# Dense parts: the first unit's up product taken from the scaled residual, with the norm applied to its result

## The edit

At the head of each dense part, the residual scaled by the gain is split into high and low parts while it is still being written, and the first unit's two steps multiply these parts (`raw_mm`) with no norm in them. Two extra token columns hold the shift, so that the same matmuls give its product with the weights: a step has 258 columns in each of two banks. The sum of squares is made beside it (the eight chunks of squares are added to two on VectorE) and is put on TensorE after the first step's last chunk. VectorE then multiplies the result of gate and up by the rsqrt, ScalarE adds the shift's gate column inside SiLU, and VectorE adds the up column and multiplies (`raw_hidden`). From the third step on, the input is the normalised residual as before. The third step has a bank of its own, the fourth waits for the first's hidden values, and the fill-in matmuls (`keep_warm`) ahead of the dense parts are gone. The order of VectorE's program in `ffn` is otherwise kept.

```diff
--- before.py
+++ after.py
...
@@ -347,6 +351,7 @@
         d_low = [split_zone(f"d_low{x}", 8 * KB * x, [SLAB]) for x in range(2)]
         d_hi = [split_zone(f"d_hi{x}", (16 + 8 * x) * KB, [SLAB]) for x in range(2)]
         w_hi = [split_zone(f"w_hi{x}", (32 + 8 * x) * KB, [SLAB]) for x in range(3)]
+        raw_hi, raw_lo = split_zone("raw_hi", 88 * KB, [KD, T + 2]), parts_at("raw_lo", [KD, T + 2], hT_at)
         h_hi, h_lo = split_zone("h_hi", 56 * KB, [KD, T]), split_zone("h_lo", 64 * KB, [KD, T])
 
         GS = (N_GROUP - 1) * P
...
@@ -503,7 +509,23 @@
 
         def place(s):
 
-            return bank[s % (2 if unit_of(s).seg == 0 else 4)]
+            seg = unit_of(s).seg
+            if seg and s == SLOTS_OF[seg][0][2] + 2:
+                return bank[4]
+            return bank[s % (2 if seg == 0 else 4)]
+
+        def raw_place(s0, x, ab):
+
+
+            return bank[(s0 + ((0, 3), (1, 2))[x][ab]) % 4][:, 0:T + 2]
+
+        def twice(v):
+
+            return v.unsqueeze(2).to_broadcast([P, KD, 2])
+
+        def shift_col(x, ab):
+
+            return tiny[:, 152 + 2 * x + ab:153 + 2 * x + ab]
 
         def next_halves(seg, r, chained):
 
@@ -747,6 +769,29 @@
                     mm(o, hi[:, cols], h_lo[:, kc, :])
                     m = mm(o, lo[:, cols], h_hi[:, kc, :])
                 return m
+
+            def raw_mm(unit, x, s0, kc):
+
+                h = unit.halves[x]
+                if kc == 0:
+                    pe.wait_ge(S["ulo_ready"], h + 1)
+                hi = w_hi[h % 3][:, :].rearrange("p (k c) -> p k c", k=KD)[:, kc, :]
+                lo = slab_low[up_slab[h][0]][:, :].rearrange("p (k c) -> p k c", k=KD)[:, kc, :]
+                for ab in range(2):
+                    o, cols = raw_place(s0, x, ab), slice(ab * P, (ab + 1) * P)
+                    mm(o, hi[:, cols], raw_hi[:, kc, :], kc == 0)
+                    mm(o, hi[:, cols], raw_lo[:, kc, :])
+                    m = mm(o, lo[:, cols], raw_hi[:, kc, :])
+                return m
+
+            def raw_norm_sum(seg):
+
+                while len(ring) % RING != 6:
+                    ring.append((None, 0))
+                ps = product("act")
+                pe.wait_ge(S["sq_sum"], seg)
+                mm(ps[:, 0:T], C("ones"), sq[:, 0, :], True)
+                mm(ps[:, 0:T], C("ones"), sq[:, 1, :]).then_inc(S["for_act"], 1)
 
             def slabs_of(unit):
 
@@ -900,23 +945,35 @@
                 members = [u for u in UNITS if u.seg == seg]
                 s0 = members[0].steps[0]
                 w("hn", KD)
-                for unit, j, s, pending in SLOTS_OF[seg][:-1]:
+                slabs_of(members[0])
+                pe.wait_ge(S["raw_split"], w("raw_split"))
+                for kc in range(KD // 2):
+                    pe.wait_ge(S["raw_split"], w("raw_split"))
+                    for x in range(2):
+                        raw_mm(members[0], x, s0, kc)
+                for x in range(2):
+                    for kc in range(KD // 2, KD):
+                        if x == 0:
+                            pe.wait_ge(S["raw_split"], w("raw_split"))
+                        m = raw_mm(members[0], x, s0, kc)
+                    m.then_inc(S["up_done"], 1)
+                    if x == 0:
+                        raw_norm_sum(seg)
+                for unit, j, s, pending in SLOTS_OF[seg][2:-1]:
                     if j == 0:
                         slabs_of(unit)
-                    if s == s0:
-                        for kc in range(KD):
-                            pe.wait_ge(S["h_split"], w("h_split"))
-                            for x in range(2):
-                                m = ffn_mm(unit, x, s + x, kc)
-                                if kc == KD - 1:
-                                    m.then_inc(S["up_done"], 1)
-                    if s <= s0 + 1:
-                        continue
+                    if s == s0 + 3:
+                        pe.wait_ge(S["gut"], s0 + 1)
                     bank_free(s, seg)
                     for kc in range(KD):
+                        if s == s0 + 2:
+                            pe.wait_ge(S["h_split"], w("h_split"))
                         m = ffn_mm(unit, j, s, kc)
                         if kc == KD - 1:
                             m.then_inc(S["up_done"], 1)
+                    if s == s0 + 3:
+                        pe.wait_ge(S["gut"], s0 + 3)
+                        ring_free(6)
                     if j:
                         down(UNITS[unit.u - 1])
                 down(members[-1])
@@ -1127,11 +1184,11 @@
 
             for l in range(LAYERS):
                 for part in range(2):
-                    norm_sum()
-                    keep_warm(6)
                     if part == 0:
                         ffn(1 + 2 * l)
                         continue
+                    norm_sum()
+                    keep_warm(6)
 
                     V = B2
                     w("hn", KD)
...
@@ -1504,6 +1559,20 @@
                 if s:
                     act.wait_ge(S["gut"], s)
                 nc.scalar.activation(act_s, place(s)[:, 0:T], ACT.Silu).then_inc(S["silu_ready"], 1)
+
+            def raw_norm(seg, gain, shift):
+
+                tables(LNEXP)
+                act.wait_ge(S["mod_ready"], seg)
+                nc.scalar.activation(raw_hi[:, :, T:T + 2], twice(shift), ACT.Copy).then_inc(S["raw_high"], 1)
+                for d in range(KD):
+                    act.wait_ge(S["x_ready"], w("x_ready"))
+                    nc.scalar.activation(raw_hi[:, d, 0:T], xT[:, d, :], ACT.Copy, scale=gain[:, d:d + 1])\
+                        .then_inc(S["raw_high"], 1)
+                for x in range(0, KD, 2):
+                    nc.scalar.activation(sq[:, x:x + 2, :], xT[:, x:x + 2, :], ACT.Square).then_inc(S["raw_sq"], 1)
+                rsqrt_of(take()[:, 0:T], rsB[:, T:2 * T], 1.0 / D, C("small", 0, 1), "rs")
+                split_h(shift=lambda j: shift[:, j:j + 1], src=sq)
 
             def moe():
 
@@ -1567,11 +1636,16 @@
                     act.wait_ge(S["down_done"], unit.u - 1)
                     nc.scalar.activation(gT_hi[b][:, j, :], gu_f[s % 2], ACT.Copy).then_inc(S["gt_hi"], 1)
 
+                def raw_silu(x):
+
+                    act.wait_ge(S["raw_gate"], w("raw_gate"))
+                    nc.scalar.activation(act_s, act_s, ACT.Silu, bias=shift_col(x, 0)).then_inc(S["silu_ready"], 1)
+
                 for unit, j, s, pending in SLOTS_OF[seg]:
                     r = s - s0
                     ahead = next_halves(seg, r, chained)
                     for x in pending:
-                        silu_of(x)
+                        raw_silu(x - s0) if x < s0 + 2 else silu_of(x)
                     if unit is None:
                         tables(LNEXP)
                     for h in ahead[:1]:
@@ -1729,8 +1803,7 @@
 
             for l in range(LAYERS):
                 V = B2
-                shift = lambda s, l=l: (lambda j: ada[:, 72 * l + 3 * s * 8 + j:72 * l + 3 * s * 8 + j + 1])
-                norm(glu_next=True, shift=shift(0))
+                raw_norm(1 + 2 * l, modg[:, l * 6, :], ada[:, 72 * l:72 * l + 8])
                 ffn(1 + 2 * l, False)
                 act.wait_ge(S["ada_step"], ada_before(2 + 2 * l))
                 for k in range(2):
...
@@ -1895,19 +1968,39 @@
                     V_.tensor_tensor(h_lo[:, j, :], hT[:, j, :], h_hi[:, j, :].bitcast(F), ALU.subtract)\
                         .then_inc(S["h_split"], 1)
 
+            def raw_shift(shift):
+
+                dve.wait_ge(S["raw_high"], w("raw_high"))
+                V_.tensor_tensor(raw_lo[:, :, T:T + 2], twice(shift), raw_hi[:, :, T:T + 2].bitcast(F),
+                                 ALU.subtract).then_inc(S["raw_split"], 1)
+
+            def raw_low(d, gain):
+
+                dve.wait_ge(S["raw_high"], w("raw_high"))
+                V_.scalar_tensor_tensor(raw_lo[:, d, 0:T], xT[:, d, :], gain[:, d:d + 1],
+                                        raw_hi[:, d, 0:T].bitcast(F), ALU.mult, ALU.subtract)\
+                    .then_inc(S["raw_split"], 1)
+
+            def raw_squares():
+
+                dve.wait_ge(S["raw_sq"], w("raw_sq", KD // 2))
+                link(V_.tensor_tensor(sq[:, 0:4, :], sq[:, 0:4, :], sq[:, 4:8, :], ALU.add))
+                V_.tensor_tensor(sq[:, 0:2, :], sq[:, 0:2, :], sq[:, 2:4, :], ALU.add).then_inc(S["sq_sum"], 1)
+
             def norm_dense(gain, shift):
 
+                rs = rsB[:, T:2 * T]
                 dve.wait_ge(S["rs"], w("rs"))
                 for j in range(KD + 2):
                     if j < KD:
-                        V_.scalar_tensor_tensor(hT[:, j, :], xT[:, j, :], gain(j), rsB[:, 0:T], ALU.mult, ALU.mult)\
+                        V_.scalar_tensor_tensor(sq[:, j, :], xT[:, j, :], gain[:, j:j + 1], rs, ALU.mult, ALU.mult)\
                             .then_inc(S["hn"], 1)
                     if j == KD:
```

(83 more changed lines are left out.)

## The program it belongs to

```python
D_FF = 2816

def rms_norm(x, gain):
    xf = x.astype(jnp.float32)
    y = xf * lax.rsqrt(jnp.mean(xf * xf, axis=-1, keepdims=True) + EPS)
    return (y * gain.astype(jnp.float32)).astype(x.dtype)

def swiglu(x, w_in, w_out):
    gate, up = jnp.split(x @ w_in, 2, axis=-1)
    return (jax.nn.silu(gate) * up) @ w_out
...
        mod = (c_act @ w_ada[l] + b_ada[l]).reshape(B, N_MOD, D_MODEL)
        sh1, sc1, gt1, sh2, sc2, gt2, sh3, sc3, gt3 = [mod[:, i, None, :] for i in range(N_MOD)]
        hn = rms_norm(h, g_ffn1[l]) * (1.0 + sc1) + sh1
        h = h + 0.5 * (1.0 + gt1) * swiglu(hn, w_ffn1_in[l], w_ffn1_out[l])
...
        mixed = jnp.concatenate([y_att, y_rwkv, y_conv], axis=-1) @ w_mix_out[l]
        h = h + (1.0 + gt2) * mixed
        hn = rms_norm(h, g_ffn2[l]) * (1.0 + sc3) + sh3
        h = h + 0.5 * (1.0 + gt3) * swiglu(hn, w_ffn2_in[l], w_ffn2_out[l])
    return h
```

## Baseline

| what | value |
|---|---|
| median of 3 runs | 1944.25 us (1939.46 to 1944.57) |
| profiled execution | 1947.83 us, span 1946.0 us |
| granted TensorE clock, mean | 0.992 of full speed |
| TensorE matmul busy | 1881.1 us, 97% of the span |
| VectorE busy | 1131.8 us, 58% |
| ScalarE busy | 759.9 us, 39% |
| chain that ended last | PE 86%, DVE 6%, ACT 3%, issue 2%, DMA 2% |

### Profiler output for the unedited kernel

The page is one execution under the profiler, slowest core; times in us unless marked ns, Lnnn a source line. Parts: engine busy times, 40 slices in busy tenths (PEclk is TensorE's granted clock), DMA queues, the critical chain, the costliest instruction groups (busy, mean ns, idle before and its releaser), DMA issues.

```text
span 1946.0 us, 29754 instructions
## 1 busy us (share of the span) xinstructions
PE 1881.1 (97%) x12374; PEld 1684.9 (87%) x12374; DVE 1131.8 (58%) x1746; ACT 759.9 (39%) x1079; POOL 31.1 (2%) x63
## 2 busy tenths in 40 slices
PE   8999989899999999999999989999999999989998
PEld 7788868778876666999997879999999997879998
DVE  1494043456666565877647648776787547645552
ACT  3222241343444445543434324434444334324442
POOL 6000000000000000000000000000000000000000
PEclk9999999899999999999999999999999999999999
DMA  9344421356699989678641055787686541034441
GB/s 265 101 146 140 146 71 44 146 192 233 253 376 369 366 335 355 229 314 324 217 152 44 1 194 213 309 323 277 225 322 279 174 152 44 4 149 151 174 177 62
DMA packets 124566, 391.56 MB, mean 201 GB/s; under 512 B 11802, under 2 KB 72516, under 8 KB 95120
## 3 DMA queue, kind: packets, MB, share of 16 engines
q1 hardware_dynamic: 122192, 387.71, 53.6%
q0 software_dynamic: 1936, 0.89, 0.2%
q10 hardware_dynamic: 304, 1.06, 0.1%
HBM read 388.58 MB, written 1.05 MB: 200 GB/s over the span
## 4 chain that ended last, share of the span: by engine, by line
PE 86%; DVE 6%; ACT 3%; issue 2%; DMA 2%; SPq 0%; DVEq 0%; ACTq 0%
PE bank L538 85%; DMA slab<-in_w_up 2%; PE bank L579 1%; ACT w_hi L1472 1%; DVE slab_low L1918 1%; DMA slab<-in_w_ffn_in 0%; DVE region L1931 0%; ACT rsB L1395 0%; DVE region L1982 0%; DVE tiny L1963 0%; DVE region L2470 0%; DVE region L2447 0%; DVE region L2468 0%; DVE hT L1903 0%; DVE region L1962 0%
## 5 line engine op out<-in xcount | busy, mean ns | idle before, releaser
L1918 DVE TENSOR_TENSOR slab_low<-slab,w_hi 128x2048 fp32r<-128x2048 f32 x152 | 348.2, 2292 | 208.1 <-ACT w_hi L1472 208.0
L538 PE MATMUL bank<-h_hi,w_hi 128*128 128x256 f32 x1408 | 396.8, 282 | 1.5 <-DVE h_lo L1910 1.5
L538 PE MATMUL bank<-h_lo,w_hi 128*128 128x256 f32 x1408 | 396.6, 282 | 0.0
L538 PE MATMUL bank<-h_hi,slab_low 128*128 128x256 f32 x1408 | 393.0, 279 | 0.0
L1472 ACT ACTIVATE w_hi<-slab 128x2048 fp32r<-128x2048 f32 x152 | 290.9, 1915 | 161.2 <-DMA slab<-in_w_ffn_in 77.8
L538 PEld LDWEIGHTS bank<-h_hi,slab_low 128*128 128x128 f32 x1408 | 267.6, 190 | 0.0
L538 PEld LDWEIGHTS bank<-h_hi,w_hi 128*128 128x128 f32 x1408 | 264.7, 188 | 3.0 <-issue 3.0
L538 PEld LDWEIGHTS bank<-h_lo,w_hi 128*128 128x128 f32 x1408 | 265.2, 188 | 0.0
L538 PE MATMUL bank<-gT_hi,d_hi 128*128 128x256 f32 x832 | 234.2, 282 | 0.8 <-DVE gT_lo L2103 0.8
L538 PE MATMUL bank<-gT_lo,d_hi 128*128 128x256 f32 x832 | 234.1, 281 | 0.0
L538 PE MATMUL bank<-gT_hi,d_low 128*128 128x256 f32 x832 | 234.1, 281 | 0.0
(11 more groups left out here) (305 smaller groups left out, 2549.6 us busy)
## 6 DMA issues: line engine op xcount, KB each, us to landing
slab<-in_w_ffn_in SPq DMA_DIRECT2D x88, 1024.0 KB, 8.7
slab<-in_w_up SPq DMA_DIRECT2D x64, 1024.0 KB, 9.1
region<-in_w_ada SPq DMA_DIRECT2D x112, 512.0 KB, 6.6
region<-in_w_ffn_out SPq DMA_DIRECT2D x44, 1024.0 KB, 5.0
region<-in_w_down SPq DMA_DIRECT2D x32, 1024.0 KB, 5.2
slab<-in_w_in SPq DMA_DIRECT2D x23, 1024.0 KB, 5.3
slab<-in_w_mix_in SPq DMA_DIRECT2D x20, 1024.0 KB, 8.8
hT<-in_w_ada SPq DMA_DIRECT2D x32, 512.0 KB, 6.1
```

The source lines that it names most:

```text
L538: return nc.tensor.matmul(o, lhsT, rhs, start=start, stop=True, skip_group_check=True)
L1918: V_.tensor_tensor(slab_low[slot][:, :], slab[slot][:, :], w_hi[h % 3][:, :].bitcast(F), ALU.subtract)\
```

## Expected

TensorE was taken to bound the dense parts; three parts losing 3.4 us each (10.2) plus 0.4 for the fourth gave +10.6, less a little for overlap: 1954 us, range 1944 to 1961.

## On the chip

Slower: a run takes 1.6% more time than it did.

The changed kernel takes 1973.14 us (median of 4 runs, 1972.1 to 1974.72), the kernel before 1942.97 us (median of 4). The ratio is 1.0157, 95% interval 1.0138 to 1.0176: slower by 1.6%. The forecast was slower too, but at 1954 us, with 1961 as its upper end.

A forecast was written before the change was run, and what follows sets the result against it.

The forecast's parts named there:

- Up matmuls start some 6.5 us sooner in each part: At the head of each of four dense parts, the first up matmul starts about 6.5 us earlier on TensorE.
- The norm factor comes 5.8 us later: Third part: with the sum of squares behind 72 up matmuls (8.6 us), the factor comes near 1365.5 instead of 1359.73.
- From the factor 15.6 us to the fourth step: VectorE, factor near 1365.5 to fourth step at 1381.1: normalising 6.3, two pieces 2.3, hidden values 3.5, piece 1.2, low slab 2.3.
- 2.3 was forecast: Third part: fourth step at 1381.1 where TensorE before reached it at 1378.8, an idle stretch and 2.3 us of loss.
- A further 1.1 us a part ahead of the down product: Fourth step's end waits for the third's hidden value, queued behind slab and down weights' low parts: 1.1 us more, 3.4 in all.
- The fourth part even, +0.4 us: The fourth dense part, which has no modulation pieces, comes out near even, at +0.4 us.

## Looking back

### Why the prediction had the direction right and the size a third of it

The kernel got slower by 1.6% (1973.14 against 1942.97 us; 1954 was forecast). The main cause: the fourth step of each dense part waits for a serial chain over VectorE and ScalarE that begins only when the norm factor (the rsqrt of the mean square) is there, and the change makes the factor 6.4 us later. TensorE stood idle for 29.7 us in four waits, and ran slowly for a while after each. Splitting the fourth step's slab before the factor comes, with the modulation pieces moved behind the chain, took the time to 1952.0 us with all else of the change in place: 21 of the 29 us by which the changed kernel was slower.

- **Up matmuls start some 6.5 us sooner in each part: right.** In the third part they start 6.2 us after the last down products begin, where it was 12.4 us.
- **The norm factor comes 5.8 us later, since its sum stands behind 72 matmuls: right, a little more.** Counted from the same event it came at 16.9 instead of 10.4 us, 6.4 us later.
- **From the factor 15.6 us to the fourth step: 16.06 us, by a path that was only half named.** The forecast added VectorE's own work. The trace has ScalarE in it too: it rounds the fourth step's slab only after the second SiLU (1390.92), and VectorE can begin the low part 1.93 us later; the last modulation piece happens to cover 1.2 us of that. With the pieces moved away the idle stretches fell from 8.0 to 5.7 us, not to 4.6, because then ScalarE was the one waited for. So in this part the fourth step came 3.4 us later than before, where 2.3 was forecast.
- **The missing term is TensorE's clock.** The forecast took idle time as idle time only. After each of the four idle stretches (8.0, 8.0, 8.0 and 5.7 us) the granted clock was between its two levels on average over the next 6.6 to 6.8 us (0.65, 0.66, 0.63, 0.73), which lost 2.1, 2.0, 2.1 and 1.6 us. In the third part the matmuls came 0.213 us apart at first, at half speed (1.2 GHz), and then at full speed (2.4 GHz). With ones products in the idle stretches, which compute nothing, the granted clock stayed at 1.00 and the kernel took 1965.0 us instead of 1973.1. The Trainium skill, page "TensorE: Matmul & The Clock Gate", section "What's actually happening", says that "the default state is throttled, and activity releases the throttle"; the trace agrees, with the numbers above.
- **A further 1.1 us a part ahead of the down product, for the third step's hidden value: not seen.** The slowed fourth step ended after that value was ready. With the clock kept up the wait appeared, 0.57 us.
- **The fourth part even, +0.4 us: wrong, it took 4.6 us longer.** It has no modulation pieces, and by the forecast's own terms the fourth step would start 12.1 us behind the factor (6.3 for the norm, 3.5 for the hidden values, 2.3 for the slab's low part). It started 13.8 us behind it (1775.40 to 1789.21). The missing piece is ScalarE: it rounds the slab only behind the second SiLU, and VectorE stood 1.25 us waiting for that. So the fourth step came 1.9 us later than before; TensorE was idle for 5.7 us there and lost 1.6 us more to the clock. ScalarE's table load is not the cause: it takes 1.28 us (1781.20 to 1782.48) but ends only 0.06 us after VectorE's part of the first hidden value is ready for the SiLU. The Trainium skill, page "ScalarE: Activation LUTs", section "What ACT_TABLE_LOAD costs", gives about 1283 ns for such a load; the trace has 1.28 us, with the SiLU 0.02 us behind it.

By the traces the four parts got longer by 6.0, 6.7, 6.8 and 4.6 us, 24.1 in all, each from the start of the last products ahead of the part to its end (forecast: 10.6). Of the 13.5 us that the sum missed, 7.8 are the clock. In the first three parts the fourth step came 0.6, 1.4 and 1.1 us later than forecast and the wait of 1.1 us behind it did not come, so that these about even out; in the fourth part the chain over ScalarE makes some 1.5 us (1.9 against 0.4). The rest is a steady pace slower by about 0.6% (in the second and fourth parts 0.1188 against 0.1181 us from one matmul to the next), about 1 us a part. The cause of that slower pace stays open; giving the tiles the old offset modulo 64 bytes did not bring it back. The 1.4 us between 24.1 and the 25.5 of the spans lie outside the dense parts. There the same 68 matmuls of a mixer took 17.47 and 15.78 us in the kernel before (granted clock 0.91 and 1.00) and 17.41 and 17.47 us in the changed one (0.91 both times); the runs of its variants have both values too, so this is not the change's doing. The profiled execution of the kernel before, at 1947.83 us, was slower than its median, which is why the spans differ by less than the medians.

What the head of a part saved (about 6 us of sum, filler and waits on TensorE) was thus given back as idle time ahead of the fourth step (8.0 us) and more. Before, three steps of matmuls, 17.1 us, lay between the factor and the fourth step and hid the work that prepares that step. The change put most of the first two ahead of the factor, where they hide the sum and the rsqrt, and left 8.1 us of matmuls to hide a chain of 16.1 us.

### What to carry to other kernels

When work is moved ahead of a late value, look at what that work was hiding behind it: follow the chain from the value to the next thing the busy engine needs, over all engines, and compare it with the matmuls that are left to cover it. An instruction placed in program order behind a late wait is late itself, even if its inputs have long been there; work that doesn't need the late value belongs in the time spent waiting for it (here the slab's split, worth 12 of the 21 us that were recovered). Price an idle stretch of TensorE with the clock that follows it.

### What the runs showed of the hardware that was not expected

- An idle stretch of 3.1 us on TensorE was enough to bring the granted clock down behind it, in all four parts of one kernel: 0.79, 0.78, 0.64 and 0.78 on average over the next 7.9 us, 1.5 to 2.5 us each. A stretch in which products of ones ran, with about 1.05 us of idle time left behind them, kept it at 1.00.
- The loss that follows an idle stretch hardly grew with it: 1.5 to 2.5 us behind 3.1 us of idle time, 1.6 us behind 5.7 and 2.0 to 2.1 us behind 8.0. In the longer stretches the clock had come down before they ended: its mean inside the three of 8 us was 0.65, 0.65 and 0.67, so part of the low time passed while TensorE had nothing to do.
